# Second block's mixers: low parts of the weights on Pool, three inverses in the same turns, first high parts cast earlier

### What is the reference?

```python
def hybrid_mixer(n, w_in, ...):
    proj = n @ w_in
    aq, ak, av, az, aa, ab, bq, bk, bv, iq, ik, iw = jnp.split(proj, SPLIT_POINTS, axis=-1)
    o_a = gated_deltanet(aq, ak, av, az, aa, ab, conv_a, a_log, dt_bias, a_out_norm)
    o_b = dsa_attention(bq, bk, bv, iq, ik, iw, q_norm, k_norm, kidx_norm, cos_a, sin_a, cos_i, sin_i)
    gates = jax.nn.sigmoid(n @ w_gate + b_gate).reshape(Bsz, T, 2, D)
    y = gates[:, :, 0] * (o_a @ w_branch_a) + gates[:, :, 1] * (o_b @ w_branch_b)
    return y @ w_out
# gated_deltanet: short convolution, silu, L2 norms of q and k, then by chunks
#   lhs = strict_lower(beta * k k^T * decay) + I ; u, w = solve(lhs, [v * beta, k * beta * exp(g)])
#   v_new = u - w S ; o = q exp(g) S + (q k^T * decay) v_new ; S = S * exp(g_last) + k^T v_new
# dsa_attention: rms norms and rope; score = sum over 8 heads of relu(iq ik^T) * iw;
#   each query keeps its top 64 of 256 keys (and the 16 meta keys); softmax attention on those
```

### What was edited?

The low parts of the 22 projection and gate chunks of each mixer are made by Pool instead of VectorE, all but the first three in quarters of 512 columns, one for each turn. The projections come in another order, k before q before v, then the index projections before the attention's. The inverses of the three tiles run in the same turns, a level in two turns instead of four; tile 0 gets small buffers of its own. The norms of k and q are separate strands. Each tile's values and advance follow in order. The top-k searches of the two query tiles go through their eight rounds together. The query norms and rotations are a strand of their own. The projections strand is now the last in each turn. The first high parts of the first mixer are cast ahead of the layer norm that follows the experts.

```diff
-            for c in (8, 0, 1, 2, 3, 4, 5, 13, 9, 10, 11, 12, 6, 7):
+            mixer_at.append(len(plan))
+            for c in (8, 2, 3, 0, 1, 4, 5, 13, 11, 12, 9, 10, 6, 7):
...
+        def on_pool(c):
+
+            return any(m <= c < m + 22 for m in mixer_at)
...
+            def prepare(self, cut):
+                while self.ahead <= min(self.c + NH - 1, self.limit - 1):
+                    cut(self.ahead)
+                    self.ahead += 1
...
-                    for c in range(6):
+                    for c, part in ((2, 0), (3, "k"), (0, 0), (1, "q"), (4, 0), (5, "v")):
                         yield from pair(c, "conv", pj.dve)
-                        if c in (3, 5):
+                        if part:
                             yield
...
                         yield
                         PB.give(("Y", L, t, l))
-                        yield
                         bank = PB.take(pe, ("dXT", L, t, l), (st.dve, ("XT", L, t, l)), keep=True)
...
                         PB.give(("dXT", L, t, l))
-                        yield
...
-                def delta_a():
-                    yield from scalars()
-                    yield from normed()
-                    for t in (0, 1):
-                        yield from inverse(t, "a")
-                        yield from values(t, "a")
-                        yield from advance(t, "a")
-
-                def delta_b():
-                    yield from until("qk")
-                    yield from inverse(2, "b")
-                    yield from values(2, "b")
-                    yield from until(("o", 1))
-                    yield from advance(2, "b")
-                    yield from col_stats(db, "o", 4, None)
-                    for i in range(4):
-                        spread(db, "o", 4, i, (db.dve, ("o normed", L, i)))
-
+
+                def delta(t):
+                    if t == 0:
+                        yield from scalars()
+                    yield from until("k")
+                    if t == 2:
+                        yield
+                    yield from inverse(t)
+                    if t:
+                        yield from until(("o", 0))
+                    yield from values(t)
+                    if t:
+                        yield from until(("o", t - 1))
+                    yield from advance(t)
+                    if t == 2:
+                        yield from col_stats(db, "o", 4, lambda i: (db.dve, ("o normed", L, i)))
...
-                weave([projections(), delta_a(), delta_b(), attention()])
+                weave([delta(0), delta(1), delta(2), norms(), queries(), attention(), projections()])
...
+            turn.limit = len(plan)
+            turn.prepare(high)
...
+                if on_pool(c):
+                    return
...
+                    cur, keep = score, [smk[:, z, NM:T2] for z in range(2)]
+                    for r in range(8):
+                        nxt = work if r % 2 else keep
                         dve.wait_ge(*ix.dve.last())
...
+                        for z in range(2):
+                            dve.e.max(mx8[z], cur[z]).then_inc(*ix.dve.up())
                         dve.wait_ge(*ix.dve.last())
+                        for z in range(2):
+                            dve.e.match_replace(nxt[z], mx8[z], cur[z], -3e38).then_inc(*ix.dve.up())
...
+            def low(c, part=slice(None)):
+
+                pool.wait_ge(*w_high.at(c))
+                return pool.e.tensor_tensor(flat_view(ringL[c % NR], c)[:, part], flat_view(ring[c % NR], c)[:, part],
+                                            flat_view(wH[c % NH], c)[:, part].bitcast(F32), ALU.subtract)
+
+            def first_low(L):
+                for c in range(mixer_at[L], mixer_at[L] + NH):
+                    low(c).then_inc(*w_low_pool.up(c))
+
+            def mixer(L):
+
+                done = set()
+
+                def until(key):
+                    while key not in done:
+                        yield
+
+                def turns(n):
+                    for _ in range(n):
+                        yield
+
+                def projections():
+                    def pair(c):
+                        c += mixer_at[L] + 1
+                        for i in range(4):
+                            if on_pool(c + NH - 1):
+                                ins = low(c + NH - 1, slice(512 * i, 512 * i + 512))
+                                if i == 3:
+                                    ins.then_inc(*w_low_pool.up(c + NH - 1))
+                            yield
+
+                    for c, part in enumerate((0, "k", 0, "q", 0, "v")):
+                        yield from pair(c)
+                        if part:
+                            yield
+                            done.add(("conv", part))
+                    for c in range(6, 13):
+                        yield from pair(c)
+                    yield
+                    yield from until(("o", 2))
+                    for c in range(13, 21):
+                        yield from pair(c)
...
+                    for l in range(1, 7 if t else 4):
+                        pool.wait_ge(*st.act.at(("MT", L, t)))
+                        if l > 1:
+                            pool.wait_ge(*st.pe.at(("Y", L, t, l - 1)))
+                        pool.e.tensor_tensor(CT[0:n, :, 0:n], MT[0:n, :, 0:n],
+                                             C("lmt", 128 * l, n, n).unsqueeze(1).to_broadcast([n, 4, n]),
+                                             ALU.mult).then_inc(*st.pool.up(("C", L, t, l)))
+                        yield
+                        yield
...
+                weave([delta(0), delta(1), delta(2), norms(), projections()])
...
```

More of the change, by code:

```diff
@@ L451, in build @@
         swa_order = [(0, 1), (2, 3), (4, 5), (8, 9), (10, 6), (7,)]
-        mix_of = {"a": (da, set_a), "b": (db, set_b)}
+        delta_of = [dm, da, db]
+        small = [x.rearrange("p (h n) -> p h n", h=4) for x in
+                 [b[:, 2048 + 64 * i:2112 + 64 * i] for b in (rX, sq) for i in range(2)] +
+                 [extra[:, 64 * i:64 * i + 64] for i in range(4)]]
+        inverse_of = [small[0:1] + [None] + small[1:], set_a, set_b]
+        values_of = [[None, None, set_a[0], small[2], set_b[2], None, small[5], None, set_b[0]], set_a, set_b]
         def tensor_program(pe):
@@ L901, in scalars, with norms, inverse @@
                     yield
[L903 to L913, removed]
+                def norms():
+                    for part, first in (("k", 4), ("q", 0)):
+                        yield from until(("conv", part))
+                        yield from col_stats(sc_, part, 4, lambda i: (sc_.dve, (part + " normed", L, i)))
+                        done.add(part)
+                def inverse(t):
+                    st, (Gd, EG, Mm, DT, MT, X, XT, Yb, CT) = delta_of[t], inverse_of[t]
                     t0, t1 = tiles[t]
@@ L971, in inverse, with values @@
                         yield
-                        if l < levels - 1:
+                        if t and l < levels - 1:
                             PB.give(("dX", L, t, l))
                         PB.give(("dXT", L, t, l))
-                        yield
-                def values(t, which):
-                    st, (wT, qe, kd, QK, u, _, XT, kb, vb) = mix_of[which]
+                def values(t):
+                    st, (wT, qe, kd, QK, u, _, XT, kb, vb) = delta_of[t], values_of[t]
                     t0, t1 = tiles[t]
                     n = t1 - t0
[L981 to L991, removed]
+                    yield from until("q")
+                    yield from until(("conv", "v"))
+                    pe.wait_ge(*sc_.dve.at(("q normed", L, 3)))
+                    pe.wait_ge(*pj.act.at(("conv silu", L, 11)))
+                    bank = PB.take(pe, ("T", L, t, 8), (st.dve, ("T", L, t, 8)), keep=True)
+                    b3 = four(bank[:, :])
+                    for h in range(4):
+                        ins = tr(b3[0:n, h, :], qkv[:, 8 + h, t0:t1], 128)
+                    ins.then_inc(*st.pe.up(("T", L, t, 8)))
                     bank = PB.take(pe, ("qk", L, t), (st.dve, ("QK", L, t)), keep=True)
@@ L998, in values @@
                     yield
+                    PB.give(("T", L, t, 8))
                     PB.give(("qk", L, t))
+                    bank = PB.take(pe, ("T", L, t, 4), (st.dve, ("T", L, t, 4)), keep=True)
+                    b3 = four(bank[:, :])
+                    for h in range(4):
+                        ins = tr(b3[0:n, h, :], qkv[:, 4 + h, t0:t1], 128)
+                    ins.then_inc(*st.pe.up(("T", L, t, 4)))
+                    yield
+                    PB.give(("T", L, t, 4))
                     bank = PB.take(pe, ("u", L, t), (st.act, ("u", L, t)))
                     u3 = four(bank[:, :])
-                    pe.wait_ge(*st.dve.at(("T", L, t, 4)))
+                    pe.wait_ge(*st.dve.at(("T", L, t, 8)))
                     for h in range(4):
@@ L1036, in advance @@
```

(146 more changed lines are left out.)

380 lines of the change are left out of this document (161 added, 219 removed).

### What did one profiled run look like?

How to read it: one execution, slowest core, us unless ns; L and a number is a source line. 1 busy time by engine, 2 the same in 40 slices (tenths; PEclk the granted TensorE clock), 3 DMA queues, 4 the chain that set the end, 5 groups by cost and what they waited for, 6 DMA issues and landing times.

```text
span 2596.4 us, 35453 instructions
## 1 busy us (share of the span) xinstructions
PE 2361.9 (91%) x15008; PEld 2111.9 (81%) x15008; DVE 1738.4 (67%) x2301; ACT 1308.5 (50%) x1620; POOL 85.7 (3%) x94
## 2 busy tenths in 40 slices
PE   6789989759999999999996898899999897799999
PEld 6689988558887887888885787688998786688999
DVE  5555443448889888888885557656774557655773
ACT  4554443437677777777774533344444433244442
POOL 0200000300000000000000001000000001000000
PEclk9899998869999999999998888799999889899999
DMA  7235443018999999999993321044445321043544
GB/s 251 81 115 194 159 152 129 17 66 325 351 340 347 352 341 347 350 345 344 362 348 122 114 82 33 5 135 138 178 158 183 98 82 49 1 130 130 179 154 139
DMA packets 162373, 482.16 MB, mean 186 GB/s; under 512 B 8992, under 2 KB 102304, under 8 KB 130976
## 3 DMA queue, kind: packets, MB, share of 16 engines
q1 hardware_dynamic: 162208, 479.83, 52.1%
HBM read 478.75 MB, written 1.05 MB: 185 GB/s over the span
## 4 chain that ended last, share of the span: by engine, by line
PE 80%; DVE 11%; ACT 5%; issue 1%; POOL 1%; SPq 1%; DMA 0%; DVEq 0%; ACTq 0%; POOLq 0%
PE pb L458 79%; ACT wH L1222 2%; DVE ringL L1779 2%; PE pb L466 2%; DVE W L1788 2%; DVE TM L1794 1%; DVE rX L1788 1%; DVE sq L1779 1%; ACT L1219 1%; DVE rX L1779 1%; DVE W L1779 1%; DVE W L2517 0%; DVE nL L1779 0%; DVE sm L1920 0%; ACT rX L1219 0%
## 5 line engine op out<-in xcount | busy, mean ns | idle before, releaser
L1779 DVE TENSOR_TENSOR ringL<-ring,wH 128x2048 fp32r<-128x2048 f32 (+1 forms) x467 | 1036.8, 2222 | 459.1 <-ACT wH L1222 458.9
L1222 ACT ACTIVATE wH<-ring 128x2048 fp32r<-128x2048 f32 (+1 forms) x467 | 866.2, 1857 | 498.3 <-PE pb L458 472.4
L458 PE MATMUL pb<-nH,wH 128*128 128x272 f32 (+1 forms) x2056 | 617.2, 300 | 34.9 <-DVE nL L1779 34.9
L458 PE MATMUL pb<-nH,ringL 128*128 128x272 f32 (+1 forms) x2056 | 602.7, 293 | 0.0
L458 PE MATMUL pb<-nL,wH 128*128 128x272 f32 (+1 forms) x2056 | 601.9, 293 | 0.0
L458 PEld LDWEIGHTS pb<-nH,wH 128*128 128x128 f32 x2056 | 403.3, 196 | 46.1 <-issue 43.3
L458 PEld LDWEIGHTS pb<-nL,wH 128*128 128x128 f32 x2056 | 403.5, 196 | 1.1
L458 PEld LDWEIGHTS pb<-nH,ringL 128*128 128x128 f32 x2056 | 403.4, 196 | 0.0
L458 PE MATMUL pb<-wH,xgH 128*128 128x512 f32 x704 | 284.6, 404 | 4.7 <-DVE ringL L1779 4.7
L458 PE MATMUL pb<-wH,xgL 128*128 128x512 f32 x704 | 280.7, 399 | 0.0
L458 PE MATMUL pb<-ringL,xgH 128*128 128x512 f32 x704 | 278.2, 395 | 0.0
(11 more groups left out here) (251 smaller groups left out, 3252.6 us busy)
## 6 DMA issues: line engine op xcount, KB each, us to landing
ring<-w_exp_in SPq DMA_DIRECT2D x176, 1024.0 KB, 4.9
ring<-w_exp_out SPq DMA_DIRECT2D x88, 1024.0 KB, 5.0
ring<-w_up SPq DMA_DIRECT2D x44, 1024.0 KB, 4.8
ring<-w_in SPq DMA_DIRECT2D x28, 1024.0 KB, 5.1
ring<-w_ffn_in SPq DMA_DIRECT2D x22, 1024.0 KB, 4.8
ring<-w_down SPq DMA_DIRECT2D x32, 704.0 KB, 4.1
ring<-w_out SPq DMA_DIRECT2D x16, 1024.0 KB, 5.2
ring<-w_gate SPq DMA_DIRECT2D x16, 1024.0 KB, 5.4
```

The costliest lines, as they stand in the source:

```text
L458: return pe.e.matmul(out, lhsT, rhs, start=start, stop=stop, **kw)
L1222: return act.e.activation(out, x, ACT.Copy, **kw)
L1779: return dve.e.tensor_tensor(out, x, y, op)
```

### How long did it take before?

| | before |
|---|---|
| median of 3 runs, us | 2603.61 (2602.77 to 2608.31) |
| profiled execution, us | 2598.19, span 2596.4 |
| TensorE, matmuls | 2361.9 us busy (91%) |
| VectorE | 1738.4 us (67%) |
| ScalarE | 1308.5 us (50%) |
| Pool | 85.7 us (3%) |

### Did it help?

The kernel now needs 2.6% less time.

The changed kernel takes 2531.85 us, median of 4 runs (2530.12 to 2533.89), beside 2605.24 us (2602.77 to 2608.31) for the kernel before on the same chip: ratio 0.9738, 95% interval 0.9718 to 0.9759, 73 us less. The profiled execution has a span of 2532.1 us, and that of the kernel before 2596.4 us: between these two the profile has 64 us to explain.

The account below looks back on a forecast made before the run. TensorE was taken to bound the mixers: 237 us work, 18 low clock and 22 idle make 277 us for about 318, so 41 saved a mixer, 82 for two, 88 with the starts: 2514 us, range 2465 to 2572.

Parts of the forecast that it names:

- 237 us of work at full clock: In each second-block mixer, TensorE was said to bound the time, with 237 us of matmul work at full clock.
- the last advance ends about 15 turns before them: In the mixer's strands, the last advance was to end about 15 turns before the projections, with the gates following at once.
- 18 us of low clock: In each mixer after the change, TensorE's lower clock level was to cost 18 us, a mean clock of 0.93.
- 22 us of idle time: In each mixer after the change, TensorE was to be idle for 22 us, where it was 41 to 45 before.
- The starts: At the mixers' starts, the first low part on the path, 2.2 us, goes, and in the first the cast, 3 to 5.
- VectorE loses about 50 of its 198 us: In each mixer, VectorE was to lose 22 low parts of 2.3 us, about 50 of its 198 us.
- The way to a slower kernel: In the mixers, Pool and VectorE slow each other, a quarter takes 2 us, TensorE waits: 2630 us; chance of slower 0.05.
- Quarters were priced as four times 1.1 us: On Pool, a chunk's four quarters were to take 4.4 us, against 6.0 us for the chunk's matmuls.

### Why the time fell by 73 us, and why not by 89

**The main cause is a pair.** The mixers' strands were put in an order that keeps products (the matmuls with the streamed weights) beside latency-bound work, and VectorE was relieved of the weights' low parts, which stood in that order in front of the small operations. Neither half does it alone. The new order with the low parts left on VectorE is 0.5% faster than the kernel before (2587.0 us beside 2598.8), the low parts moved to Pool in the old order are 0.5% slower (2613.2 us), and both together are 2.6% faster (2531.9 us beside 2605.2). Two effects that added up would have given nothing. Of the new order, the inverses' turns and the place of the gates were tried by themselves; the joint top-k search, the order of the projections and the separate norms and query strands were not.

**Why the relief pays only in the new order.** A low part costs VectorE 2.29 us, and often some 2 us more, in which it stands waiting for ScalarE's cast. In the old order all low parts lie in stretches where TensorE has a chunk of 48 matmuls to do for each, 6.0 us; in the long latency-bound stretch between, 92 us without a product, none starts. With the low parts moved to Pool in that order, this stretch and the gates behind it took the same time, and the projections 161 us instead of 156. That is not for lack of low parts on the critical path. In the first mixer of the kernel before the chain runs through nine of them, 17 us, and 18 us of casts. With the move they leave it but for the first, and 34 us more of TensorE's own matmuls stand in their place. One VectorE operation on that chain is held back by Pool for 6 us (6.60 us for 0.69), so by estimate the relief itself gains 1 or 2 us there. In the new order the inverses of three tiles run beside the projections and the softmax units beside the gates, so low parts stand before things that TensorE needs next: the chain then has 14 of them, 31 us, in the first mixer. With just the gates' low parts on VectorE, the kernel takes 27 us more, all of it behind the start of the gates; with all 22, 56 us more. The projections' 14 were not run alone, but with all 22 the gates start 10 us later and take 16 us longer in the first mixer, so the loss lies in both stretches. The 2 us of waiting were not separated from the 2.3 us of work.

**What the new order brings, once VectorE is free.** Before, the projections were used up 156 us after the first mixer's first matmul, and the gates waited for the last tile's output until 248 us. Now the projections last until 208 us and the gates follow at once, 40 us earlier. The output itself is there at 155 us, so 53 us of its lead are slack. The gates take 77 us instead of 70, being run beside attention, and that leaves 34 us. With tile 1's inverse held until tile 0 is finished, as it was before, the gates start 16 us later and the kernel takes 31 us more; with the gates held until attention is done, 39 us more.

**Why the order alone brings so little.** With the low parts on VectorE the gates start at 218 us, still 30 us earlier than before, but then take 93 us instead of 70. The end comes only 8 us earlier. The last row maximum of attention comes 275 us after the first matmul, where the kernel before had it at 279 and the changed kernel at 253: attention ended hardly sooner, and the gates left over run behind it.

**What it is made of, in the profile.** The two mixers' strands shrink from 322 and 315 to 285 us each for the same 1878 matmuls. TensorE's work at full clock is the same, 236 to 239 us. In the first mixer the time at 1.2 GHz falls from 28% of 322 us to 14% of 285 us, worth 25 us, and idle time from 41 to 26 us, worth 14. In the second they are worth 9 and 20 us. With the gates behind attention, that stretch has a clock of 0.73, and 0.90 where they run beside it: the matmuls put into the thin stretch also make others in it quicker (32 of 128x128 took 461 ns on average in the one and 300 ns in the other). The Trainium skill, "TensorE: Matmul & The Clock Gate", part 1, says that the throttled clock is the default and that activity releases it; these two clocks agree.

**Point by point against the forecast of 2514 us (2465 to 2572), 89 us less:**

- *TensorE bounds the mixers, with 237 us of work at full clock.* Right: 239 and 237 us.
- *The inverses fit beside the projections, the last advance ends about 15 turns before them, and the gates follow at once.* Right, and nearly to the turn: 187 products, 15.6 turns of 12, are left when the last output is there, and the gates follow without a gap. But the forecast gave order and relief no separate price, and had no term for what a low part in front of a small operation costs, which is why it could not tell that the order needs the relief.
- *18 us of low clock and 22 us of idle time are left, 277 us a mixer, 82 us saved for two.* The mechanism held and the saving was put too large: 20 and 23 us of low clock and 26 and 25 us idle, 285 us a mixer. The 18 and the 22 us were set without a working, so that they came within 5 us is in part luck. From the first matmul to the last gate 34 and 28 us are saved, 62 in all. 232 of the 384 gate matmuls still run alone after attention, in 29 us, and from 1600 to 1640 us, during the top-k search, VectorE is busy 36.1 of 40 us with TensorE at clock 0.81.
- *The starts give 3 to 5 us in the first mixer, and 6 us in all.* Too large. The gap between the last operation of the norm and the first matmul fell from 2.35 to 0.24 us in the first mixer, and was 0.34 us both before and after in the second, whose first low parts were never late. With the 62 us that is the 64 us between the two profiled executions. The forecast is 25 us above that; by the medians it is 16 us above, because the profiled execution of the kernel before is 7 us below its median and that of the changed kernel 2 us above. That much of the nearness is chance.
- *VectorE loses about 50 of its 198 us.* It loses 34, to 165 us. Pool gives some back: VectorE's operations with two inputs in SBUF take longer beside it. One kind of 128x512 went from 693 to 4226 ns on average, 7 us for its two, and two kinds of 128x272, from 443 to 757 and 684 ns, add 3 us. The norms, now separate, do one more reciprocal, 2 us. The other 5 us are spread over small operations.
- *The way to a slower kernel: a Pool quarter takes 2 us beside VectorE.* It takes 1.30 us, 0.20 more than a 128x512 operation of Pool did before. TensorE waited for masks, but no wait of it for a quarter is in the waits of either mixer. The other half of that fear was right, that VectorE is slowed. In the old order with the move alone, one operation held back for 6 us and the slower first low part (4.5 us instead of 2.2) are both on the chain.
- *Quarters were priced as four times 1.1 us.* They cost 5.2 us, where one whole operation costs 4.5, and are still right: with whole low parts the kernel takes 30 us more. In the first mixer's chain low parts on Pool then make 14 us instead of 3, and TensorE waits 6 us longer for masks of the inverses that stand behind them.

The Trainium skill, "GPSIMD Engine Reference", section 3.1, gives 4497 ns on Pool and 2293 ns on VectorE for a two-input operation of 2048 columns; the traces here have 4541 and 2293 ns and agree.

### To carry to other kernels

Before moving work off an engine, look at what stands behind it in that engine's order: taking 50 us a mixer off VectorE was worth nothing where TensorE had a chunk to do meanwhile, and 56 us in all where small operations waited behind them. When a schedule is tightened, look for the large operations that it now puts in front of the critical small ones, and try both changes together, since either alone may measure as nothing. When a result comes earlier, look at when its user could have started: of 94 us here, the gates took 42. On a slow helper engine, cut long operations so that short urgent ones fit between.

### What did the runs show of the hardware?

A VectorE operation with two inputs in SBUF was held back by a whole row of Pool operations, not by one. VectorE's timeline of the changed kernel, then Pool's over the same time:

```profile
1475.04 0.69 DVE L1797 TENSOR_TENSOR W<-pk,W 128x512 f32<-128x512 f32 x1
1475.65 1.75 DVE L1797 TENSOR_TENSOR W<-W,pk 128x512 f32<-128x512 f32 x1
1477.43 7.76 DVE L1797 TENSOR_TENSOR W<-pk,W 128x512 f32<-128x512 f32 x1
1485.12 1.83 DVE L1812 RECIPROCAL TM<-TM 4x272 f32<-4x272 f32 x1
```

```profile
1475.05 1.81 POOL L2668 TENSOR_TENSOR ringL<-ring,wH 128x512 fp32r<-128x512 f32 x1 [11.60 <-ACT wH L1247]
1476.82 0.74 POOL L2724 TENSOR_TENSOR extra<-sq,pk 16x64 f32<-16x64 f32 x1
1477.52 1.08 POOL L2724 TENSOR_TENSOR kv<-sq,pk 128x512 f32<-128x512 f32 x1
1478.58 1.26 POOL L2668 TENSOR_TENSOR ringL<-ring,wH 128x512 fp32r<-128x512 f32 x1
1479.81 1.08 POOL L2724 TENSOR_TENSOR W<-W,pk 128x512 f32<-128x512 f32 x1
1480.85 1.26 POOL L2668 TENSOR_TENSOR ringL<-ring,wH 128x512 fp32r<-128x512 f32 x1
1482.08 0.29 POOL L2724 TENSOR_TENSOR extra<-sq,pk 16x64 f32<-16x64 f32 x1
1482.34 1.08 POOL L2724 TENSOR_TENSOR kv<-sq,pk 128x512 f32<-128x512 f32 x1
1483.39 1.25 POOL L2668 TENSOR_TENSOR ringL<-ring,wH 128x512 fp32r<-128x512 f32 x1
1489.65 1.11 POOL L2724 TENSOR_TENSOR W<-W,pk 128x512 f32<-128x512 f32 x1 [5.01 <-PE pb L477]
```

The operation at 1477.43 us is of the same kind as the one at 1475.04, which took 0.69 us. It took 7.76 us and ended within 0.6 us of the end of the row, in which eight Pool operations follow each other without a gap. With each low part as one operation, the same group took 1734 ns on average instead of 4226. Pool loses too: its quarter at 1475.05 us, begun beside VectorE's operations, took 1.81 us instead of 1.3. The Trainium skill, "GPSIMD Engine Reference", section 8, says that Pool shares its SBUF interfaces with VectorE and that operations with two SBUF inputs are in contention; the trace agrees, and adds that the wait lasts over several Pool operations. Here it cost little, since TensorE was at work from 1478.7 to 1498.0 us on the chain.
